# Mixer and mixture-of-experts step: seven weight slots, rearranged first pair, and the last pair's rows added by one-hot matmuls

## What was changed

- A seventh weight slot is laid out. It is loaded once the copy of the tokens has left, and the refills follow in the order of experts: 7 and 8, 9 and 10, up to expert 31 alone. The buffers for gathered rows move.
- First pair: the table of extra blocks is made ahead of the first gate/up product, ScalarE does the first SiLU before it scales the second pair's rows, and its table is loaded in the router stage. TensorE transposes the third pair's rows behind the first down product. A second small table gives each place of the last pair its router weight.
- Last pair: its result isn't scattered. ScalarE scales it by the router weights as it copies it out of PSUM, and for each tile of 128 tokens TensorE multiplies it by a one-hot matrix (token against place), and VectorE adds the product from PSUM to the tokens. The last pair's places in `moe_results` are filled with zeros ahead of the first pair.
- The tokens are loaded again from `moe_rows` into `hf`, and the norm's weights into `nlb`, behind the last refill; the results of pairs 0 to 14 are loaded when the scatter of pair 14 has landed.

```diff
--- before.py
+++ after.py
@@ -64,7 +64,7 @@
 NP = NE // 2
 XP = XB // 2
 NPC = NBLK // 2
-SLOTS = 6
+SLOTS = 7
 GX = 3
 RB = 4
 NSMALL = 14
@@ -134,8 +134,11 @@
 
 
         ident = sb("ident", [P, P])
+        ones_at = place[0]
         ones = sb("ones", [P, P])
+        before_at = place[0]
         before = sb("before", [P, P])
+        causal_at = place[0]
         causal = sb("causal", [P, P], I32)
         causal8 = sb("causal8", [ND, ND], I32)
         inseq = sb("inseq", [ND, DB])
@@ -149,6 +152,7 @@
         gnh = sb("gnh", [P, DV // P + 1])
         wtap = sb("wtap", [P, 3, H])
         hist = sb("hist", [P, H, DB * 2])
+        wr_at = place[0]
         wr = sb("wr", [P, KD, NR])
         rb = sb("rb", [P, NR])
         nfT = sb("nfT", [P, KD])
@@ -158,10 +162,21 @@
         slots = sb("slots", [P, NPC], I32)
         curs = sb("curs", [P, 1], I32)
         curd = sb("curd", [P, 1], I32)
+        lg_at = place[0]
         lg = sb("lg", [P, NT, NR])
         wts = sb("wts", [P, 2, NT])
+        wslot = sb("wslot", [P, 1])
+        tok = sb("tok", [P, 1])
         dlast = [sb(f"dlast{i}", [P, H]) for i in range(2)]
         mark = sb("mark", [P, 64])
+        const_end = place[0]
+
+        def over(name, tile_at):
+            return sb(name, [P, P], at=tile_at)
+
+        iota_t = over("iota_t", lg_at)
+        hot_l = [over(f"hot_l{i}", a) for i, a in enumerate((ones_at, before_at, causal_at, wr_at, wr_at + 4 * P))]
+        place[0] = const_end
         zone_p = place[0]
         raw = [sb(f"raw{i}", [P, GW]) for i in range(2)]
         wh, wl = [], []
@@ -280,26 +295,31 @@
         assert place[0] <= zone_b + 4 * 4 * D
 
         SLOT = 3 * 4 * GW
-        slot_at = [zone_a, zone_a + SLOT, zone_v - SLOT, zone_p, zone_p + SLOT, zone_v]
+        slot_at = [zone_a, zone_a + SLOT, zone_v - SLOT, zone_p, zone_p + SLOT, zone_v, zone_v + SLOT]
         wgu = [sb(f"wgu{i}", [P, 2, GW], at=a) for i, a in enumerate(slot_at)]
         wd = [sb(f"wd{i}", [P, GW], at=a + 2 * 4 * GW) for i, a in enumerate(slot_at)]
 
-        xg = [sb(f"xg{i}", [P, DX], at=None if i else zone_v + SLOT) for i in range(GX)]
-        gx = [sb(f"gx{i}", [P, KD, P], at=zone_b if i else None) for i in range(2)]
-        assert zone_v + SLOT + 4 * (GX * DX + D) <= zone_h
-
-        yb = [sb(f"yb{i}", [P, D], at=None if i else zone_b + 4 * D) for i in range(2)]
-        nlb = sb("nlb", [P, D])
+        xg = [sb(f"xg{i}", [P, DX], at=None if i else zone_v + 2 * SLOT) for i in range(GX)]
+        assert place[0] <= zone_h + 4 * NT * DX
+
+        gx0 = sb("gx0", [P, KD, P], at=zone_b)
+        yb = [sb(f"yb{i}", [P, D]) for i in range(2)]
+        gx = [gx0, sb("gx1", [P, KD, P])]
         assert place[0] <= zone_v - SLOT
 
         si = sb("si", [P, DE], at=zone_h + 4 * NT * DX)
         hm = [sb(f"hm{i}", [P, DE]) for i in range(2)]
         hT = [sb(f"hT{i}", [P, DE // P, P]) for i in range(2)]
         junk = sb("junk", [P, D], at=zone_h + 4 * NT * DX)
-
-        y2 = [sb(f"y2{i}", [P, 2, D], at=None if i else zone_a) for i in range(NT)]
+        hot_r = sb("hot_r", [P, 2, NT, B], at=zone_h + 4 * NT * DX)
+        hot_w = sb("hot_w", [P, 2, NT, 2])
+
+        hf = sb("hf", [P, NT, D], at=slot_at[4])
+        nlb = sb("nlb", [P, D])
+        assert place[0] <= slot_at[4] + SLOT
+        y2 = [sb(f"y2{i}", [P, 2, D], at=None if i else slot_at[5]) for i in range(NT)]
         yo = [sb(f"yo{i}", [P, D]) for i in range(2)]
-        assert place[0] <= zone_b
+        assert place[0] <= slot_at[6] + SLOT
 
         ps = ctx.enter_context(nc.psum_tensor("ps", [P, 8, 512], F32))
         pair = [ps[:, 0:2, :], ps[:, 2:4, :]]
@@ -335,7 +355,7 @@
         m_mul, m_hi, m_ready, h_ready = (sem(n) for n in ("m_mul", "m_hi", "m_ready", "h_ready"))
         rows_out, ht_full, xr_ready, lg_full, lg_ready = (
             sem(n) for n in ("rows_out", "ht_full", "xr_ready", "lg_full", "lg_ready"))
-        wr_ready, nl_in = sem("wr_ready"), sem("nl_in")
+        z_out, ws_ready, hot_last, lp_full = (sem(n) for n in ("z_out", "ws_ready", "hot_last", "lp_full"))
         mk_ready, w_exp, r_act, r_pos, hot_ready, tab_full, idx_ready, hotx_ready, tabx_full, xinfo_ready = (
             sem(n) for n in ("mk_ready", "w_exp", "r_act", "r_pos", "hot_ready", "tab_full", "idx_ready",
                              "hotx_ready", "tabx_full", "xinfo_ready"))
@@ -510,20 +530,25 @@
             for a in range(2):
                 load_gate_up(sp, 5, a)
             load_down(sp, 5)
-            for i in range(SLOTS // 2, NP):
-                sp.wait_ge(gu_half, i - SLOTS // 2 + 1)
-                for e in (2 * i, 2 * i + 1):
+            sp.wait_ge(rows_out, 16 * NT)
+            for a in range(2):
+                load_gate_up(sp, 6, a)
+            load_down(sp, 6)
+            for i in range((NE - SLOTS + 1) // 2):
+                refill = [e for e in (2 * i + SLOTS, 2 * i + SLOTS + 1) if e < NE]
+                sp.wait_ge(gu_half, i + 1)
+                for e in refill:
                     load_gate_up(sp, e, 0)
-                sp.wait_ge(gu_full, i - SLOTS // 2 + 1)
-                for e in (2 * i, 2 * i + 1):
+                sp.wait_ge(gu_full, i + 1)
+                for e in refill:
                     load_gate_up(sp, e, 1)
-                sp.wait_ge(dn_full, i - SLOTS // 2 + 1)
-                for e in (2 * i, 2 * i + 1):
+                sp.wait_ge(dn_full, i + 1)
+                for e in refill:
                     load_down(sp, e)
-                if i == SLOTS // 2:
-                    sp.wait_ge(xinfo_ready, 1)
-                    sp.dma_start(nlb[:, :], norm_final.rearrange("(a d) -> a d", a=1).to_broadcast((P, D))
-                                 ).then_inc(nl_in, 16)
+            sp.dma_start(hf[:, 0:NPT, :], rows_d[0:SEQ, 0:D].rearrange("(n p) d -> p n d", p=P)).then_inc(h_in, 16)
+            sp.dma_start(hf[0:ND, NPT, :], rows_d[SEQ:T, 0:D]).then_inc(h_in, 16)
+            sp.dma_start(nlb[:, :], norm_final.rearrange("(a d) -> a d", a=1).to_broadcast((P, D))
+                         ).then_inc(nm_in, 16)
 
             nx = sp.value_load(xinfo[0:1, XB:XB + 1], min_val=0, max_val=XP)
             sp.wait_ge(dn_full, NP)
@@ -647,6 +672,9 @@
                 store_rows(i)
             pool.wait_ge(w_used, G_END)
             pool.wait_ge(rows_out, 16 * NT)
+            pool.wait_ge(lg_ready, NT)
+            c(pool.memset(xg[GX - 1][:, 0:D], 0.0))
+            c.sync()
             pool.wait_ge(idx_ready, 1)
 
             def gather(i):
@@ -665,9 +693,17 @@
                     out=res_d, out_offset=bass.IndirectOffsetOnAxis(ap=slotd[:, i:i + 1].bitcast(U32), axis=0),
                     in_=yb[i % 2][:, :], in_offset=None, bounds_check=2 * T - 1, oob_is_err=False).then_inc(y_out[i % 2], 16)
 
-            for i in range(GX):
+            for i in range(GX - 1):
                 gather(i)
-            for i in range(NP):
+            pool.indirect_dma_start(
+                out=res_d, out_offset=bass.IndirectOffsetOnAxis(ap=slotd[:, NP - 1:NP].bitcast(U32), axis=0),
+                in_=xg[GX - 1][:, 0:D], in_offset=None, bounds_check=2 * T - 1, oob_is_err=False).then_inc(z_out, 16)
+            pool.wait_ge(w_exp, 1)
+            pool.iota(iota_t[:, :], pattern=[[1, P]], base=0, channel_multiplier=0,
+                      allow_small_or_imprecise_dtypes=True).then_inc(r_const, 1)
+            pool.wait_ge(z_out, 16)
+            gather(GX - 1)
+            for i in range(NP - 1):
                 if i + GX < NP:
                     gather(i + GX)
                 scatter(i)
@@ -675,9 +711,9 @@
             pool.wait_ge(xinfo_ready, 1)
             nx = pool.value_load(xinfo[0:1, XB:XB + 1], min_val=0, max_val=XP)
             for p in range(2):
-                pool.wait_ge(y_out[p], 16 * NP // 2)
-            pool.wait_ge(hm_ready, NP)
+                pool.wait_ge(y_out[p], 16 * (NP // 2 - p))
             with pool.If(nx > 0):
+                pool.wait_ge(hm_ready, NP)
                 with pool.Fori(0, XP) as j:
                     with pool.If(nx > j):
                         pool.tensor_copy(curs[:, :], slots[:, bass.ds(j + NP, 1)]).then_inc(e_cur, 1)
@@ -942,6 +978,7 @@
             act.activation(rt["gx"][:], rt["gd"][:], ACT.Exp).then_inc(r_act, 1)
             act.wait_ge(w_exp, 2)
             act.activation(rt["ex"][:], rt["dd"][:], ACT.Exp).then_inc(r_act, 1)
+            act.activation(gnh[:, 2:3], gnh[:, 0:1], ACT.Silu)
 
 
             def scaled_block(dst, ready):
@@ -957,6 +994,8 @@
             def block_t(i):
 
                 act.wait_ge(xgt_full, i + 1)
+                if i == 1:
+                    act.wait_ge(xinfo_ready, 1)
                 if i >= 2:
                     act.wait_ge(gu_full, i - 1)
                 scaled_block(gx[i % 2], gx_ready)
@@ -976,12 +1015,18 @@
                     act.wait_ge(xinfo_ready, 1)
                 if i >= 2:
                     act.wait_ge(y_out[i % 2], 16 * (i // 2))
```

(110 more changed lines are left out.)

## The program it belongs to

```python
T = 576; D_MODEL = 1024; N_GROUPS = 4; EXPERTS_PER_GROUP = 8; TOP_K = 2; D_EXPERT = 256
...
def hmoe(xn, w_group_router, b_group_router, w_expert_router, b_expert_router, w_gate, w_up, w_down):
    B, L, D = xn.shape
    xt = xn.reshape(B * L, D)
    T = xt.shape[0]
    g_prob = jax.nn.softmax((xt @ w_group_router).astype(jnp.float32) + b_group_router.astype(jnp.float32), axis=-1)
    g_top, g_idx = lax.top_k(g_prob, 1)
    e_logits = ((xt @ w_expert_router).astype(jnp.float32)
                + b_expert_router.astype(jnp.float32)).reshape(T, N_GROUPS, EXPERTS_PER_GROUP)
    e_sel = jnp.take_along_axis(e_logits, g_idx[:, :, None], axis=1)[:, 0]
    e_top, e_idx = lax.top_k(jax.nn.softmax(e_sel, axis=-1), TOP_K)
    weights = g_top * (e_top / jnp.sum(e_top, axis=-1, keepdims=True))
    expert_id = g_idx * EXPERTS_PER_GROUP + e_idx
    combine = jnp.einsum('tk,tke->te', weights,
                         jax.nn.one_hot(expert_id, N_EXPERTS, dtype=jnp.float32)).astype(xn.dtype)
    y = jnp.zeros((T, D), dtype=xn.dtype)
    for gi in range(N_GROUPS):
        sl = slice(gi * EXPERTS_PER_GROUP, (gi + 1) * EXPERTS_PER_GROUP)
        hg = jax.nn.silu(jnp.einsum('td,edh->teh', xt, w_gate[sl])) * jnp.einsum('td,edh->teh', xt, w_up[sl])
        y = y + jnp.einsum('teh,ehd->td', hg * combine[:, sl, None], w_down[sl])
    return y.reshape(B, L, D)

def trunk(...):
    ...
        m, c_new, s_new = mixer(rmsnorm(h, norm_mix[l]), ...)
        h = h + m
        h = h + hmoe(rmsnorm(h, norm_ffn[l]), ...)
    return rmsnorm(h, norm_final), ...
```

## Where the time went without the edit

| | |
|---|---|
| time, median of 3 runs (lowest to highest) | 901.96 us (896.92 to 902.31) |
| time of the profiled execution, and its span | 897.71 us, 895.7 us |
| TensorE busy, share of the span | 788.2 us, 88% |
| VectorE, ScalarE, GpSimd busy | 290.6, 258.2, 80.5 us |
| bytes moved, mean rate | 173.18 MB, 193 GB/s |
| rate in each of 8 slices of 22.4 us, 649 to 829 us | 406 to 412 GB/s |
| weights of an expert, by issue | gate 2 x 512 KB, up 2 x 512 KB, down 1024 KB |
| `wgu` from gate, up; `wd`: issue to landing, median | 11.1, 16.7; 18.7 us |

### Profiler output for the unedited kernel

How to read it: one execution, slowest core, us unless ns; L and a number is a source line. 1 busy time by engine, 2 the same in 40 slices (tenths; PEclk the granted TensorE clock), 3 DMA queues, 4 the chain that set the end, 5 groups by cost and what they waited for, 6 DMA issues and landing times.

```text
span 895.7 us, 12717 instructions
## 1 busy us (share of the span) xinstructions
PE 788.2 (88%) x5304; PEld 636.3 (71%) x5304; DVE 290.6 (32%) x516; ACT 258.2 (29%) x463; POOL 80.5 (9%) x122
## 2 busy tenths in 40 slices
PE   4999978999999999999999989998999977778830
PEld 3998978999989899999989989975333332223210
DVE  6223242566446361221374534133100000000017
ACT  6226242545311133422231211222322322212102
POOL 2000001000202210000000000111111101100004
PEclk8999989999999999999999989999899999999975
DMA  8512113011435543312216158476799999999936
GB/s 230 148 50 90 52 47 94 1 48 52 138 117 169 161 142 94 94 52 92 95 48 200 51 219 318 189 291 214 260 412 410 409 409 408 407 407 406 358 131 219
DMA packets 83333, 173.18 MB, mean 193 GB/s; under 512 B 13266, under 2 KB 50642, under 8 KB 82708
## 3 DMA queue, kind: packets, MB, share of 16 engines
q1 hardware_dynamic: 76292, 154.28, 47.5%
q0 software_dynamic: 6992, 18.21, 5.6%
HBM read 161.96 MB, written 17.90 MB: 201 GB/s over the span
## 4 chain that ended last, share of the span: by engine, by line
PE 70%; SPq 15%; DVE 4%; DMA 4%; ACT 3%; issue 2%; POOL 1%; POOLq 0%; DVEq 0%; ACTq 0%
PE ps L1574 50%; SPq L399 12%; PE ps L1896 5%; SPq L404 3%; PE ps L1913 3%; DMA wgu<-w_up 2%; PE ps L1683 1%; DMA xin<-x_prompt 1%; PE ps L1742 1%; PE ps L1888 1%; PE ps L1823 1%; PE ps L1590 1%; PE ps L1592 1%; PE ps L1731 1%; PE ps L1695 1%
## 5 line engine op out<-in xcount | busy, mean ns | idle before, releaser
L1574 PE MATMUL ps<-xh,wh 128*128 128x288 f32 x832 | 184.4, 300 | 4.5 <-ACT hist L817 2.5
L1574 PE MATMUL ps<-xh,wl 128*128 128x288 f32 x832 | 181.6, 297 | 0.0
L1574 PE MATMUL ps<-xl,wh 128*128 128x288 f32 x832 | 181.5, 297 | 0.0
L1037 DVE TENSOR_TENSOR wl<-raw,wh 128x2048 fp32r<-128x2048 f32 x36 | 82.9, 2304 | 189.3 <-ACT wh L721 189.2
L1574 PEld LDWEIGHTS ps<-xh,wh 128*128 128x128 f32 x832 | 135.9, 190 | 8.7 <-issue 5.1
L1896 PE MATMUL ps<-wgu,gx 128*64 128x512 f32 x512 | 119.5, 614 | 25.6 <-DMA wgu<-w_up 25.1
L1574 PEld LDWEIGHTS ps<-xh,wl 128*128 128x128 f32 x832 | 135.8, 190 | 0.0
L1574 PEld LDWEIGHTS ps<-xl,wh 128*128 128x128 f32 x832 | 135.8, 190 | 0.0
L1896 PEld LDWEIGHTS ps<-wgu,gx 128*64 128x64 f32 x512 | 39.6, 141 | 103.6 <-issue 102.8
L721 ACT CAST wh<-raw 128x2048 fp32r<-128x2048 f32 x36 | 68.6, 1905 | 58.0 <-PE ps L1574 30.8
L1516 DVE SCALAR_TENSOR_TENSOR hm<-ps,xg,si 128x256 f32<-128x256 f32 x16 | 7.7, 484 | 220.5 <-ACT si L969 220.5
(11 more groups left out here) (312 smaller groups left out, 975.3 us busy)
## 6 DMA issues: line engine op xcount, KB each, us to landing
wgu<-w_gate SPq DMA_DIRECT2D x64, 512.0 KB, 11.1
wgu<-w_up SPq DMA_DIRECT2D x64, 512.0 KB, 16.7
wd<-w_down SPq DMA_DIRECT2D x32, 1024.0 KB, 18.7
raw<-w_in SPq DMA_DIRECT2D x26, 1024.0 KB, 5.3
raw<-w_gla_out SPq DMA_DIRECT2D x4, 1024.0 KB, 5.2
raw<-w_o SPq DMA_DIRECT2D x4, 1024.0 KB, 5.2
y<-moe_results SPq DMA_DIRECT2D x4, 1024.0 KB, 8.0
moe_rows<-h POOLq DMA_DIRECT2D x4, 520.0 KB, 3.0
```

Of the source, the lines that this page charges most:

```text
L1037: tt(wl[par][:, :], raw[par][:, :], wh[par][:, :].bitcast(F32), ALU.subtract).then_inc(lo_ready, 1)
L1574: last.append(mm(out, left(a, k), right(b, k, o), start=k == 0 and n == 0, stop=k == k_tiles - 1 and n == 2))
```

## Measured

The edit hardly moved the run time (-0.43%).

| | before | changed |
|---|---|---|
| time, median of 20 runs (lowest to highest) | 899.32 us (894.33 to 902.58, and one of 4365.55) | 894.54 us (890.89 to 901.18) |
| profiled execution's span | 895.7 us | 892.5 us |
| VectorE busy | 290.6 us | 298.1 us |
| bytes moved | 173.18 MB | 175.54 MB |

The changed kernel is faster by 0.4%: ratio 0.9957, 95% interval 0.9939 to 0.9975. That is 3.9 us of the 899 before, where 13 were forecast.

The account below looks back on a forecast made before the run. The prediction took the weight stream, some 410 GB/s from about 640 us, as the bound. The last weight 11 us earlier plus a tail 2 us shorter made 13 us, from 902 to 889 us, range 881 to 897.

Parts of the forecast that it names:

- the weight stream bounds the experts: From about 640 us to the last weights at 851.7 us, weights stream at some 410 GB/s; TensorE needs less time.
- the rearranged first pair closes the stream's second gap: First pair's down product ends about 7 us earlier, closing most of the 8 us unused from 628 to 641.5 us.
- the load into the seventh slot delays the refills by only 3 us: First gather, sharing queues with that load, takes about 7.2 instead of 4.3 us; refills start some 3 us later.
- strongest rival: Seventh slot's load delays the first pair as much as it saves, VectorE adds 7 us: 909 us; no separate chance.
- the last weight lands 11 us earlier: End of the weight stream: net of both gaps and the later refills, the last weight lands near 841 us.
- the tail shrinks by 2 us: Behind the last weight: 42 us instead of 44, with VectorE starting about 11 us behind it rather than 20.
- the five added VectorE passes cost little beside the earlier start: In the tail: five more VectorE passes of about 1.25 us each, within a net tail gain of 2 us.

## Afterwards

### Why the forecast of 13 us was wrong: the parts pay for each other

The kernel became faster by 0.4% (ratio 0.9957, interval 0.9939 to 0.9975), 3.9 us and not the forecast 13. The main cause: the load into the seventh weight slot shares the DMA engines with the first gather of token rows and so delays all refills by 7.7 us, as much as the slot saves. The new way of the last pair pays for its earlier start with longer VectorE work. What is left is the gain of the rearranged first pair. With the first pair's old order beside seven slots and the new last pair, the kernel took 1.0042 of the time before: these two parts by themselves made it 3.8 us slower, and the rearrangement brings 7.6 us there. With six slots beside the new orders it took 0.9978, with the last pair scattered as before 0.9950: the intervals of both overlap that of the changed kernel, so neither part shows a gain of its own. Below, moments are counted from the start of TensorE's first product for the router's tables wherever that is said.

**That the weight stream bounds the experts: right.** From 646 us on, the rates stay near 410 GB/s in both traces. The time goes with the moment at which the stream is full and with what stands behind its end.

**That the rearranged first pair closes the stream's second gap: right.** From the start of the first gate/up product to the end of the first down product it is 16.3 us instead of 21.8, and the rates around 632 us no longer fall. With the old order a gap of three slices (182, 76, 13 GB/s) came back and the down product ended 9.8 us later.

**That the load into the seventh slot delays the refills by only 3 us: wrong, it was 7.7.** The first refill came 22.6 us behind the first table product instead of 14.9. The forecast had the longer gather (3 us; 8.3 against 4.3 us, so 4 in fact), and left out what follows on TensorE. It idles 4.4 us for the rows, then its granted clock is 0.50 for 9.6 us: the transposes take 1.95 instead of 1.2 us, the tables that now stand ahead of the first product end 0.8 us after the scaled rows, and the product's first half takes 5.9 us instead of 3.7. Together 3.9 + 0.75 + 0.8 + 2.2 = 7.7 us, just what a 3.1 MB slot saves at 410 GB/s. The forecast had named this, a delay as long as the saving, as part of its strongest rival, and gave little chance to it. With that load held until the gather had landed, TensorE's wait for the rows was 0.6 us, the refill came at 16.9 us, the last down product ended 4.6 us earlier and the kernel took 0.9917 of the time before (interval 0.9891 to 0.9943). The Trainium skill, "DMA: Bandwidth & Descriptors", section Queues, rings and completion order, says that each DMA engine takes turns between the queues that have work for it; the trace agrees: GpSimd's gather took 8.3 us beside the sync queue's load, at an engine share of 1.03, and 4.3 us at 0.53.

**That the last weight lands 11 us earlier: wrong, the last gate/up weights landed 4.6 us earlier.** They landed at 847.1 us instead of 851.7, and the last down product ended 4.5 us earlier, so what was saved there did come back. The refills' delay, 7.7 instead of 3 us, takes 4.7 of the missing 6.4 us. For the rest, the likely reason is the order of the last loads. 32 experts over seven slots leave expert 31 to be refilled alone. So its gate/up weights are loaded behind the down weights of expert 30, where before both experts' down weights (2 MB) came behind the last gate/up weights. That puts 1 MB more ahead of them, 2.6 us by an estimate from the 410 GB/s. The last down weights, at the very end of the stream, landed 6.0 us earlier (851.3 instead of 857.3). The same shows between seven slots free of the gather's delay and six: the last down weights came 6.9 us earlier, the last gate/up weights 2.8 us, and the last down product ended 4.1 us earlier, for a slot that holds 7.7 us of loads. In the changed kernel the reload of the tokens, issued 3.5 us behind the last gate/up load, landed 0.9 us ahead of it, so it used the engines at the same time. No run changed the order of these loads, so how the rest divides stays open.

**That the tail shrinks by 2 us: wrong, it grew by 1.4.** From the last gate/up weights to the end it was 45.4 us; 44.0 before, and 42 forecast. Nearly all of this lies behind the last down product, from where it grew from 34.6 to 35.9 us. The forecast took the results to be queued right behind the tokens' own reload, with VectorE starting 11 us behind the last weight. It started 15.0 us behind it. The sync queue still waited for the last pair's down product ahead of the branch for extra blocks, until 856.7 us, while the scatter it needed was done at 851.9. Still, moving that wait gained nothing (0.9968, interval 0.9945 to 0.9992): the reload was issued at 851.1 us, but the fourth tile's add started at 870.70 us as against 870.71. At the time the DMA engines were finishing the reload of tokens and norm weights, with a share of 0.15 from 852 to 856.8 us, and the last of these, 512 KB issued at 836.9 us, landed only 21.7 us later. That a few late engines hold each following transfer would explain both, but no run here shows the engines one by one, so it stays an inference. The Trainium skill, same page, section Why a DMA increments its semaphore by 16 and not by 1, states that a transfer runs on up to 16 engines that finish independently and is complete only when all have; the low share with a load still open fits that.

**That the five added VectorE passes cost little beside the earlier start: wrong.** The reload of the results was issued 5.2 us sooner behind the last down product, and VectorE's row from the first add to the last norm took 26.8 us instead of 20.7: the passes cost what the earlier start gave, and a little more. With the last pair scattered as before, this row took 20.7 us again and the kernel 0.9950 of the time before, no slower than with the new way (0.9957). With only the add left out (so that part of the sum is missing), it was 0.9922: about 3 us of the passes' 6.1 came back, and 3.0 us turned into waits for the output's stores, as all norms then stood behind all adds.

Sum from the traces: the last gate/up weights 4.6 us earlier, less 0.1 us up to the end of the last down product and 1.3 us behind it, is 3.2 us, the difference of the spans.

### What to carry to other kernels

A prefetch put into an idle stretch of the queues is free only if nothing on the critical path uses the queues there: a small gather that starts the next stage should land first, and the large load be issued behind it. When refills are moved, look at the order of the last ones too: what counts is when the load lands that the longest remaining work waits for, and so how many other loads stand ahead of it. When two kernels' waits for the last load are compared, check that it is the same load in both. When a transfer is meant to start earlier, read all waits that its queue has ahead of it, and then whether the engines are free to move it.

### What the runs showed of the hardware that was not expected

- TensorE's granted clock fell to 0.50 for 9.6 us behind 8.9 us in which it had been busy for half the time, waiting 4.4 us in one piece. It fell also without such a wait: where the gather landed early, TensorE was busy 3.0 of 3.6 us with transposes and tables of 9 columns, and the next 5.5 us ran at 0.69. With filler products in place of the tables (5.7 us of transposes and fillers at 0.51 ahead of it) the same gate/up product ran at 1.00 and took 7.1 us, against 8.8 where the gather landed early and 9.3 in the changed kernel.
- Behind a full stream the mean share of the DMA engines falls while loads are still open: through 0.85, 0.33 and 0.15 over the 13 us from 844 to 856.8 us. Five loads of 4.7 MB in all issued into that state took 9.2 us to deliver the first, against 5.2 us when issued 5.8 us later.
